# Score products on unpadded operands in the second block, and the nk mask earlier in the chunk solver

### What does this kernel compute?

```python
    def step(state, inp):                      # first block, for each token
        r_t, w_t, k_t, v_t, kk_t, b_t = inp
        sa = jnp.einsum('bhij,bhj->bhi', state, -kk_t)
        state = (state * w_t[:, :, None, :] + sa[..., None] * b_t[:, :, None, :]
                 + v_t[..., None] * k_t[:, :, None, :])
        return state, jnp.einsum('bhij,bhj->bhi', state, r_t)
...
    def one_block(qi):                         # second block, both attentions
        s = jnp.einsum('bhgqd,bhkd->bhgqk', qi, k, preferred_element_type=jnp.float32) * scale
        p = jax.nn.softmax(s, axis=-1)
        return jnp.einsum('bhgqk,bhkd->bhgqd', p.astype(v.dtype), v)
```

### What does the change do?

In the solver VectorE multiplies "nk" by its mask after the two "fourth" sums and ahead of the two "eighth" sums, where before it did so after "d31"; `SOLVE_STEP` follows, so that the semaphore counts fit the new order. TensorE's order (`SOLVE_DONE`) stays. In the second block the score products contract over 64 partitions (grouped heads) or 96 (latent heads). A grouped head's queries lie on one half of the partitions; where its key head lies on the same half, the key is read in place, and else from `ksw`, which holds the two key heads with their halves swapped. Two 64x512 copies fill `ksw`; gone are four 64x512 copies and two 64x1024 memsets into `k_pad`, and two 32x3072 memsets of `qm` and `km`.

```diff
-SOLVE_STEP = ("rhs", "up", "lo", "start", "off", "mu", "nb", "fourth0", "fourth1", "eighth0", "eighth1",
-              "d30", "d31", "nk", "apply0", "next1", "y10", "y11", "y20", "y21", "ecol0", "fcol0", "ecol1", "fcol1")
+SOLVE_STEP = ("rhs", "up", "lo", "start", "off", "mu", "nb", "fourth0", "fourth1", "nk", "eighth0", "eighth1",
+              "d30", "d31", "apply0", "next1", "y10", "y11", "y20", "y21", "ecol0", "fcol0", "ecol1", "fcol1")
...
-            for name in ("fourth", "eighth", "d3"):
+            for e in range(2):
+                add(f"fourth{e}", by_slot(d_up, e), 4 + e, by_slot(d_up, e))
+            masked("nk", nk_up, 0, "upper_incl")
+            for name in ("eighth", "d3"):
                 for e in range(2):
                     add(f"{name}{e}", by_slot(d_up, e), 4 + e, by_slot(d_up, e))
-            masked("nk", nk_up, 0, "upper_incl")
             done("apply0")
...
-    k_pad = sqk
-    sb("ksw_free", [P, TT])
+    ksw = sb("ksw", [P, TT])
...
                 if hd < GQ:
-                    last = mm(bank[:, 0:nk], qk[:, hd // 2, q], k_pad[:, 2 * (hd // (GQ // KVH)) + hd % 2, 0:nk],
+                    hi = slice((hd % 2) * HD, (hd % 2 + 1) * HD)
+                    same = hd % 2 == hd // (GQ // KVH)
+                    key = qk[hi, 3, 0:nk] if same else ksw[hi, 0:nk]
+                    last = mm(bank[:, 0:nk], qk[hi, hd // 2, q], key, start=True, stop=True)
+                else:
+                    last = mm(bank[:, 0:nk], qm[0:MQK, hd - GQ, q], km[0:MQK, hd - GQ, 0:nk],
                               start=True, stop=True)
-                else:
-                    last = mm(bank[:, 0:nk], qm[:, hd - GQ, q], km[:, hd - GQ, 0:nk], start=True, stop=True)
...
-            for padded in (qm, km):
-                step(i, v.memset(padded[MQK:P, :, :], 0.0), pool_dve)
-
...
-            by_half = k_pad.rearrange("p (v e) t -> p v e t", e=2)
             for e in range(2):
-                step(i, v.memset(by_half[(1 - e) * HD:(2 - e) * HD, :, e, :], 0.0), nrm_dve)
-            for kv in range(KVH):
-                for e in range(2):
-                    step(i, v.tensor_copy(by_half[e * HD:(e + 1) * HD, kv, e, :],
-                                          qk[kv * HD:(kv + 1) * HD, 3, :]), nrm_dve)
+                step(i, v.tensor_copy(ksw[(1 - e) * HD:(2 - e) * HD, :], qk[e * HD:(e + 1) * HD, 3, :]), nrm_dve)
```

More of the change, by code:

```diff
@@ L2221 @@
     "wide_high": 32, "wide_low": 32, "wide_half": 32, "wide_relu": 32, "wide_act": 96, "wide_added": 48,
-    "in_evac": 13, "nrm_act": 8, "nrm_sum": 14, "nrm_dve": 16, "rows_back": 1, "rot_done": 8,
-    "mla_done": 14, "mla_evac": 10, "pool_dve": 19, "pool_done": 1, "sc2_done": 48, "sm2_max": 96,
+    "in_evac": 13, "nrm_act": 8, "nrm_sum": 14, "nrm_dve": 12, "rows_back": 1, "rot_done": 8,
+    "mla_done": 14, "mla_evac": 10, "pool_dve": 17, "pool_done": 1, "sc2_done": 48, "sm2_max": 96,
     "sm2_norm": 96, "sm2_act": 48, "pt2_done": 48, "pt2_ready": 48, "av2_done": 48, "av2_out": 12,
@@ L3387, in build_second @@
     NRM_ACT_QK_SQ, NRM_ACT_QK_STD, NRM_ACT_C_SQ, NRM_ACT_C_STD = 1, 3, 4, 8
-    NRM_DVE_QK, NRM_DVE_ROPE, NRM_DVE_CQ, NRM_DVE = 4, 5, 15, 16
+    NRM_DVE_QK, NRM_DVE_ROPE, NRM_DVE_CQ, NRM_DVE = 4, 5, 11, 12
     IN_EVACS = 2 + 2 + 2 + 2 + 2 + 3
```

### Where does the old version spend its time?

The page is one execution under the profiler, slowest core; times in us unless marked ns, Lnnn a source line. Parts: engine busy times, 40 slices in busy tenths (PEclk is TensorE's granted clock), DMA queues, the critical chain, the costliest instruction groups (busy, mean ns, idle before and its releaser), DMA issues. The chain is left out here.

```text
span 2525.4 us, 41440 instructions
## 1 busy us (share of the span) xinstructions
PE 2474.5 (98%) x17335; PEld 2074.6 (82%) x17335; DVE 1591.4 (63%) x2222; ACT 1028.0 (41%) x1357; POOL 98.9 (4%) x179
## 2 busy tenths in 40 slices
PE   8999999999999999999999999999999998999999
PEld 7999989999999999899999644564788887657999
DVE  7887757788888877577888443642444442454555
ACT  5455424454454455344544322642222222253333
POOL 2010000001101100000011000000000000000000
PEclk9999999999999999999999999999999999999999
DMA  8776404557767864046478622001523331312452
GB/s 289 253 252 223 148 3 149 186 172 256 271 224 259 280 208 154 3 134 200 149 268 273 236 85 67 17 2 65 174 93 100 100 100 35 100 34 67 151 194 73
DMA packets 270806, 381.95 MB, mean 151 GB/s; under 512 B 9593, under 2 KB 235209, under 8 KB 268994
## 3 DMA queue, kind: packets, MB, share of 16 engines
q1 hardware_dynamic: 251628, 314.47, 38.0%
q0 software_dynamic: 18128, 64.20, 7.1%
q10 hardware_dynamic: 902, 1.15, 0.2%
HBM read 366.13 MB, written 13.65 MB: 150 GB/s over the span
## 5 line engine op out<-in xcount | busy, mean ns | idle before, releaser
L704 PE MATMUL ps<-span 128*128 128x512 f32 x1280 | 454.0, 399 | 1.4 <-issue 1.2
L635 PE MATMUL ps<-span,w_low 128*128 128x256 f32 x1440 | 408.2, 283 | 0.0
L706 PE MATMUL ps<-span,w_low 128*128 128x256 f32 x1280 | 359.5, 281 | 0.0
L633 PE MATMUL ps<-span 128*128 128x256 f32 x1216 | 348.7, 287 | 7.7 <-DVE span L1585 4.7
L1603 DVE TENSOR_TENSOR w_low<-ring,span 128x2048 fp32r<-128x2048 f32 x131 | 299.6, 2287 | 75.6 <-ACT span L1267 75.3
L1267 ACT ACTIVATE span<-ring 128x2048 fp32r<-128x2048 f32 x131 | 250.5, 1914 | 128.0 <-DMA ring<-in_ffn_w_in 107.7
L704 PEld LDWEIGHTS ps<-span 128*128 128x128 f32 x1280 | 240.6, 188 | 59.7 <-issue 1.7
L635 PEld LDWEIGHTS ps<-span,w_low 128*128 128x128 f32 x1440 | 277.1, 192 | 0.0
L634 PE MATMUL ps<-span 128*128 128x256 f32 x864 | 245.5, 284 | 0.0
L633 PEld LDWEIGHTS ps<-span 128*128 128x128 f32 x1216 | 234.0, 192 | 11.8 <-DVE w_low L1603 4.8
L706 PEld LDWEIGHTS ps<-span,w_low 128*128 128x128 f32 x1280 | 241.9, 189 | 0.0
(11 more groups left out here) (476 smaller groups left out, 5395.2 us busy)
## 6 DMA issues: line engine op xcount, KB each, us to landing
ring<-in_ffn_w_in SPq DMA_DIRECT2D x88, 1024.0 KB, 8.8
ring<-in_w_mlp SPq DMA_DIRECT2D x64, 1024.0 KB, 5.4
wmod<-in_w_mod POOLq DMA_DIRECT2D x96, 512.0 KB, 6.8
ring<-in_ffn_w_out SPq DMA_DIRECT2D x44, 1024.0 KB, 5.1
ring<-in_w_mix_in SPq DMA_DIRECT2D x26, 1024.0 KB, 5.3
ring<-in_xattn_w_kv SPq DMA_DIRECT2D x16, 1024.0 KB, 5.5
mod_scratch<-mod_acc POOLq DMA_DIRECT2D x24, 512.0 KB, 6.2
ring<-mod_scratch SPq DMA_DIRECT2D x12, 1024.0 KB, 5.0
```

Of the source, the lines that this page charges most:

```text
L633: mm(dst, w_hi, x_hi, start=start, stop=False, **more)
L635: return mm(dst, w_lo, x_hi, start=False, stop=stop, **more)
L704: mm(ps[bank + m].rearrange("p (w t) -> p w t", w=2), hi[:, k, cols], span[:, :, k, :], start=(k == 0), stop=False, skip_group_check=True)
L706: last = mm(ps[bank + m][:, 0:T], lo[:, k, cols], h_high[:, k, :], start=False, stop=(k == KD - 1), skip_group_check=True)
```

### What were the times without the change?

| | |
|---|---|
| median of 3 runs | 2527.49 us (2523.74 to 2529.07) |
| profiled execution, own time | 2527.49 us |
| span in its profile | 2525.4 us |
| TensorE products busy | 2474.5 us, 98% |
| TensorE weight loads busy | 2074.6 us, 82% |
| VectorE busy | 1591.4 us, 63% |
| ScalarE busy | 1028.0 us, 41% |
| mean granted clock of TensorE | 0.994 |

### What was expected?

The prediction took handoffs between TensorE, ScalarE and VectorE to pace the chunk solver, and saved VectorE work in the second block to lie mostly in waits for TensorE. Sum: 2527.5 + 6.2 - 0.5 = 2533.2 us, range 2528.5 to 2537.5.

### Faster or slower?

Run time went up by 0.66%.

| | before | after |
|---|---|---|
| median | 2527.49 us (5 runs, 2523.53 to 2529.07) | 2541.02 us (5 runs, 2539.24 to 2542.45) |
| ratio | | 1.0066, 95% interval 1.005 to 1.0084 |
| profiled execution, own time | 2527.49 us | 2545.68 us |
| span in its profile | 2525.4 us | 2543.7 us |
| VectorE busy | 1591.4 us | 1575.9 us |

The kernel became slower by 13.5 us by the medians (12.6 to 21.2 us by the interval of the ratio). The profiled execution after is 4.7 us above the median after, so its differences are read stretch by stretch and not as one sum.

The account below looks back on a forecast made before the run.

Parts of the forecast that it names:

- one term with the wrong sign: Second block: fewer memsets and copies, 64-row score products at unchanged cost; perhaps -0.5 us in all.
- The chunk solver: First block's solver: early nk mask delays the eighth adds, TensorE starts d3 1.54 us late; four solves, about +6.2 us.
- VectorE's saved work in the second block: Per layer 5.2 us of memsets fall in waiting; 1.8 of memsets, 0.95 of copies ahead of L3285 give at most 0.2 us.
- the price of the score products with 64 rows: Second block's attention: score products keep their columns; a 64-row pair takes the 0.70 us of a 128-row pair.
- The strongest case for a faster kernel: Attention loops paced by handoffs: each of 72 score steps 0.1 us shorter, 7.2 us, about 2526 us; faster given 0.08.

### Why was the prediction wrong?

The forecast was 2533.2 us (2528.5 to 2537.5): +6.2 us from the solver, and -0.5 us from the second block. The kernel took 2541.02 us. The direction was right. Of the 7.8 us missed, 4.9 us are one term with the wrong sign (-0.5 us said, +4.4 us measured), and of the rest one part is time at half clock, for which there was no term, and one stays open.

**The chunk solver: right.** It was said that the nk mask ahead of the eighth sums would hold TensorE back by 1.54 us in each of four solves, and that nothing would give it back. The shift between equal products of the two traces grew by 1.29 to 1.66 us a solve, 6.3 us in all, with TensorE idle for 1.44 us ahead of the d3 products. The sum fits better than its parts: the first solve, from which the 1.54 us was read, lost only 1.29 us, as the nk products took 1.02 us there in the kernel before and 0.66 us in the fourth solve, and the other three lost 1.65 or 1.66 us each. With only the mask moved ahead of the eighth sums the kernel took 2534.81 against 2525.41 us (ratio 1.0032, interval 1.0018 to 1.0047). With the mask behind the eighth sums and still ahead of the d3 sums it took 2525.49 against 2527.18 us (ratio 1.0002, interval 0.9987 to 1.0017), no measurable difference.

**VectorE's saved work in the second block: right.** It was said that the memsets and copies lie where VectorE waits next. With the 10.5 us of memsets of the latent operands gone, and these operands read with 96 rows, the ratio was 1.0004 (0.9987 to 1.0021) and the same instructions kept their places in the trace. In the kernel after the change VectorE's wait for ScalarE in layer 0 is 4.15 us, where it was 0.86 us. (The two copies less save 0.8 us a layer, where 0.95 us was said.)

**The step that failed: the price of the score products with 64 rows.** It was said that they keep their columns and that a pair takes the 0.70 us of a pair with 128 rows, so that the second block gains 0.5 us. A pair does take 0.70 us. The price is paid by the next instruction. While a 128-row score product streams, the weights of the transposes behind it are already loaded (0.44 us after the first load of the score step, 0.10 us ahead of the transposes). Behind a 64-row product the load comes only 0.63 us after that first load, when the 0.70 us of the pair are nearly over, and together with the transposes. A step over the 256 context keys (score products, transposes, value products) grows from 1.42 to 1.58 us, and one over 512 keys by the same 0.15 us.

Reading only 64 rows of the same padded operands in the grouped score products, with nothing else changed, cost 4.4 us in the trace and gave 2532.01 against 2525.41 us (ratio 1.0024, interval 1.0012 to 1.0037); with all of the second block's change and the solver as before, the ratio was 1.0031 (1.0017 to 1.0044). Reading 96 rows of the latent operands cost nothing (1.0006, 0.9989 to 1.0022), and there the load still comes 0.43 us ahead of the transposes. So it isn't the lower height as such that costs, but the change from products of 64 rows to transposes of 128 rows behind them; 96 rows behave like 128 there. It is one new change in a step and not two: the way into the score products leads from value products of another width (128*64), and their weights were loaded only at their own start in the kernel before too, with the same 0.17 us of idle time.
The Trainium skill, page "TensorEngine Tiling (Array Packing)", section "Key Properties", states that a change of the tiling mode drains TensorE; the modes that it lists have 64 rows and 128 rows as different ones. By that rule the grouped steps get a drain; the traces agree, with a load that starts together with its product.

The strongest case for a faster kernel, narrower operands that shorten each score step by 0.1 us, didn't come true: the grouped steps became longer, and the latent ones over 512 keys took the same 2.51 us in both traces.

It could have been read before. The pair of rows that was compared (128-row and 64-row products in the first block's attention, 0.70 us each) held the duration of the products, not the loads around them. In the same loop the trace before has both kinds of load (weight loads first, then the products; 128*128 means 128 rows and 128 columns of weights):

```profile
310.87 0.41 PEld L795 LDWEIGHTS ps<-hank,consts_sb 128*128 128x128 f32 x2
311.40 0.29 PEld L797 LDWEIGHTS ps<-mk,mq 64*128 64x128 f32 x2
311.72 0.40 PEld L799 LDWEIGHTS ps<-mk,mq 64*128 64x128 f32 x2
312.24 0.31 PEld L808 LDWEIGHTS ps<-consts_sb,prob 128*128 128x128 f32 x3
312.72 0.19 PEld L817 LDWEIGHTS ps<-probT,mv 128*64 128x64 f32 x2 [0.17 <-issue]
```

```profile
311.08 0.38 PE L795 MATMUL ps<-hank,consts_sb 128*128 128x128 f32 x2
311.40 0.70 PE L797 MATMUL ps<-mk,mq 64*128 64x256 f32 x2
311.93 0.38 PE L799 MATMUL ps<-mk,mq 64*128 64x128 f32 x2
312.25 0.55 PE L808 MATMUL ps<-consts_sb,prob 128*128 128x128 f32 x3
312.72 0.65 PE L817 MATMUL ps<-probT,mv 128*64 128x256 f32 x2
```

Between equal shapes of the weights (into L795, into L799) the load runs 0.21 us ahead of its products; where the height changes (into L797, into L808), or the width (into L817), load and product start together.

**What was left out: the clock.** Both mechanisms together are 6.3 + 4.4 = 10.7 us by the traces; the medians differ by 13.5 us, and the interval of the ratio starts at 12.6 us. Taking only executions with a mean clock of 0.994 or 0.995, the kernel before has a median of 2527.3 us (12 executions), the one after 2539.6 us (10), the one with the solver's part alone 2533.6 us (7) and the one with the second block's part alone 2532.9 us (8): at equal clock the change costs some 12.4 us, and its parts 6.4 and 5.7 us. What the medians show above that, 1.1 us here and 3.1 us over all recorded executions (2542.3 us of 22 against 2526.8 us of 58), is put down to time at half clock, which is more frequent after the change: 12 of the 22 executions had a mean clock of 0.992 or less, 3 of 58 before. Within 35 executions of the kernel before, those at 0.993 had a median of 2529.7 us (14 executions) and those at 0.996 one of 2523.8 us (10). The remaining 1.7 us, between 10.7 and 12.4 us, stays open; one unit in the third digit of the mean clock goes with about 2 us, so part of it can be the coarse comparison.

Each of the two losses goes with a lower clock, also alone. None of the 58 executions of the four kernels that have the early mask, the 64-row products or both had a mean clock above 0.995, where 25 of the 58 before had, and 13 of the 36 of the three kernels that cost nothing (96 rows, with and without the memsets, and the mask behind the eighth sums). How the losses bring it about is seen in one trace only: with the mask alone, half clock began 1.3 and 1.4 us behind two of its four new idle times. That these idle times cause it is likely and not proved. Why the long stretches (17 us) fall where they fall stays open. Both were in the second block, one in the attention with all of the change, one ahead of it with the second block's part. Idle time just ahead doesn't explain the first: TensorE had stood still for 0.81 us there, and for 1.34 us at the same place in the kernel before, which kept its full clock.

**The main cause of the measured outcome:** two independent losses on TensorE's path, about 6.3 us from TensorE waiting for the sums behind the early mask and about 4.4 us from the transposes' weight loads, which no longer run ahead behind score products of 64 rows, with more time at half clock on top (in the executions at equal clock 12.4 of the 13.5 us remain), while the VectorE work that was saved had been off the path.

### What carries over to other kernels?

In this kernel a product of fewer rows wasn't cheaper (0.70 us a pair with 64 and with 128 rows), and where weights of another shape follow, the loading ahead is lost: compare the start of the next weight load with the start of its product, not the duration of the product. Count the changes of shape in a loop before and after: one that is there already costs nothing new. Zero filling that lies in an engine's waiting time was free here, and it saved TensorE such a change. Before an operation is moved up in an engine's order, look at what stands behind it there and who waits for that: behind those two sums, the same mask cost at most 0.3 us a solve in place of 1.3 to 1.7 us.

### What did the runs show of the hardware?

- The change from a 64-row product to a 128-row load cost 0.10 us up to the start of the transposes (0.63 in place of 0.53 us from the first score product), and 0.06 us more within them (0.37 in place of 0.31 us from the first transpose to the value products). 96 rows cost nothing (ratio 1.0006).
- Weights of 128*64 behind 128*128, and the other way round, are also loaded only together with the start of their product (312.72 us for both in the first block's attention, 1620.30 and 1620.31 us in the second's), where equal shapes have the load 0.21 us ahead.
- A TensorE idle for 1.43 us was followed by 3.4 us at half clock in two of the four solves of one execution, and in none of the four of another with the same idle times. Within one kernel, executions of different mean clock lay some 6 us apart (2523.8 us at a mean clock of 0.996, 2529.7 us at 0.993).
